# Gate matmuls of a recurrent branch: other order, all banks, a fifth weight slot, and attention low parts on another engine

**Profiler page.** One profiled execution on the slowest core, in us unless ns is written; L12 is line 12 of the kernel. 1 busy time (PEld: TensorE's weight loads), 2 busy tenths in 40 slices (PEclk: granted clock), 3 DMA queues, 4 the chain that ended last, 5 costly groups with the idle time before them and its releaser, 6 DMA issues.

```text
span 1347.5 us, 24036 instructions
## 1 busy us (share of the span) xinstructions
PE 1334.7 (99%) x8393; PEld 1237.0 (92%) x8393; DVE 1058.8 (79%) x1656; ACT 811.5 (60%) x1218; POOL 137.0 (10%) x134
## 2 busy tenths in 40 slices
PE   9999999999999999999999999999999999999997
PEld 8999989999999999999999899998888888888886
DVE  6769879876666664456698799758999999999987
ACT  5466577435333333343666684358888888888885
POOL 3200012002000000000000030021012012022010
PEclk9999999999999999999999999999999999999999
DMA  7533354445444444444533444586999999999993
GB/s 259 182 120 97 108 172 141 147 142 178 145 148 142 140 141 142 143 140 147 154 109 107 160 151 152 158 347 239 410 395 394 399 387 375 398 383 373 403 355 140
DMA packets 83258, 297.21 MB, mean 221 GB/s; under 512 B 9568, under 2 KB 11104, under 8 KB 83168
## 3 DMA queue, kind: packets, MB, share of 16 engines
q1 hardware_dynamic: 77904, 278.19, 58.4%
q0 software_dynamic: 5120, 17.67, 4.4%
q10 hardware_dynamic: 144, 0.14, 0.0%
HBM read 284.45 MB, written 11.51 MB: 220 GB/s over the span
## 4 chain that ended last, share of the span: by engine, by line
PE 92%; DVE 4%; ACT 2%; DMA 2%; issue 0%; SPq 0%; DVEq 0%; ACTq 0%
PE ps L1498 19%; PE ps L1500 18%; PE ps L1499 18%; PE ps L1837 10%; PE ps L1841 10%; PE ps L1838 10%; DVE wlo L946 1%; DMA raw<-w_mix 1%; PE ps L1598 1%; PE ps L1873 1%; PE ps L1661 1%; PE ps L1574 1%; DVE whi L952 1%; PE ps L1614 1%; PE ps L1828 0%; ACT whi L550 0%
## 5 line engine op out<-in xcount | busy, mean ns | idle before, releaser
L946 DVE TENSOR_TENSOR wlo<-raw,whi 128x1024 fp32r<-128x1024 f32 x230 | 284.6, 1238 | 125.1 <-ACT whi L550 116.5
L1026 DVE TENSOR_TENSOR mwlo<-mraw,mwhi 128x1024 fp32r<-128x1024 f32 x290 | 343.7, 1221 | 30.3 <-ACT mwhi L550 25.7
L550 ACT ACTIVATE mwhi<-mraw 128x1024 fp32r<-128x1024 f32 x290 | 303.9, 1061 | 57.0 <-PE ps L1841 54.6
L550 ACT ACTIVATE whi<-raw 128x1024 fp32r<-128x1024 f32 (+1 forms) x208 | 216.8, 1045 | 197.1 <-DMA raw<-w_mix 122.2
L1498 PE MATMUL ps<-xuh,whi 128*128 128x336 f32 x576 | 183.2, 318 | 1.4 <-DVE xul L957 1.4
L1499 PE MATMUL ps<-xul,whi 128*128 128x336 f32 x576 | 181.3, 315 | 0.0
L1500 PE MATMUL ps<-xuh,wlo 128*128 128x336 f32 x576 | 181.2, 315 | 0.0
L1498 PE MATMUL ps<-xnh,whi 128*128 128x336 f32 (+1 forms) x544 | 174.3, 320 | 0.8 <-DVE wlo L946 0.8
L1500 PE MATMUL ps<-xnh,wlo 128*128 128x336 f32 (+1 forms) x544 | 170.8, 314 | 0.0
L1499 PE MATMUL ps<-xnl,whi 128*128 128x336 f32 (+1 forms) x544 | 170.7, 314 | 0.0
L1837 PE MATMUL ps<-mwhi,xeh 128*128 128x512 f32 x384 | 152.7, 398 | 0.2 <-ACT xeh L550 0.2
(11 more groups left out here) (332 smaller groups left out, 2563.6 us busy)
## 6 DMA issues: line engine op xcount, KB each, us to landing
mraw<-w_moe SPq DMA_DIRECT2D x292, 512.0 KB, 8.5
raw<-w_mix SPq DMA_DIRECT2D x159, 512.0 KB, 3.5
raw<-w_ffn SPq DMA_DIRECT2D x72, 512.0 KB, 3.5
tok_d<-xt POOLq DMA_DIRECT2D x6, 224.0 KB, 3.3
ysum_d<-zero POOLq DMA_DIRECT2D x3, 448.0 KB, 11.3
ysum<-ysum_d POOLq DMA_DIRECT2D x3, 448.0 KB, 10.0
o_y<-nt SPq DMA_DIRECT2D x8, 160.0 KB, 1.9
kc<-kc_in POOLq DMA_DIRECT2D x2, 512.0 KB, 6.0
```

The lines of the kernel that those rows point to most:

```text
L550: return nc.scalar.activation(out, in_, ACT.Copy)
L946: v.tensor_tensor(wlo[c % RING][:, :, :], raw[c % RING][:, :].rearrange("p (k n) -> p k n", n=P), f32(whi[c % RING][:, :, :]), ALU.subtrac ...
L1026: v.tensor_tensor(mwlo[q % MRING][:, :, :], mraw[q % MRING][:, :].rearrange("p (k n) -> p k n", n=512), f32(mwhi[q % MSPLIT][:, :, :]), AL ...
```

**Old kernel.**

| | before |
|---|---|
| median of 3 runs | 1349.04 us (1348.24 to 1350.71) |
| the profiled execution's own time | 1349.42 us |
| its span in the profile | 1347.5 us |
| PE busy (matmuls) | 1334.7 us, 99% |
| PEld busy (weight loads) | 1237.0 us, 92% |
| DVE busy (VectorE) | 1058.8 us, 79% |
| ACT busy (ScalarE) | 811.5 us, 60% |
| POOL busy (GpSimd) | 137.0 us, 10% |
| share of PE in the chain that ended last | 92% |
| granted TensorE clock, mean | 0.998 |

**Task.**

```python
z = rmsnorm(x) @ w_in                       # q, k, v, xr, yr, two merge gates
att = attention(q, k, v, caches, sinks)
xc = conv4(xr)
xb = xc.reshape(b, l, 16, 80)               # 16 blocks of 80 columns
r = sigmoid(einsum(xb, w_a) + b_a)          # "gates": block-diagonal products
i = sigmoid(einsum(xb, w_i) + b_i)
a = exp(-8 * r * softplus(-lam))
h = linear_scan(a, sqrt(1 - a*a) * i * xc)
rec = h * gelu(yr)
x += (sigmoid(ga) * (att @ w_att_proj) + sigmoid(gr) * (rec @ w_rec_proj)) @ w_out
```

**Patch.** In the PE program each pair first makes its five whole products and then the four groups of half-row products; the outputs of successive pairs go round all eight banks; ScalarE evacuates output 4 first, then 0 to 3. The fifth gate chunk of each layer has a slot of its own in SBUF and is loaded right behind the fourth. VectorE splits only five of eight tiles of every second gate chunk. The low parts of the attention output move from eight GpSimd instructions to two of VectorE behind the last low part of Y's weights.

```diff
+C_SIDE = C_G + 4
+GATE_ORDER = (4, 0, 1, 2, 3)
+def places(c):
+    return c - sum(c > b + C_SIDE for b in BASE)
+def slot(c):
+    return RING if c - C_SIDE in BASE else places(c) % RING
...
+        raw_at = [10752 + 4096 * i for i in range(RING)] + [114368]
+        def gate_bank(pair, i):
+            return ps[(5 * pair + i + 2) % 8]
...
 # sync engine
+                stream(w_mix[l], c0, first, C_SIDE)
+                sy.dma_start(raw[RING][:, :], w_mix[l, C_SIDE]).then_inc(raw_loaded[RING], 16)
+                for j in range(C_SIDE + 1, C_SIDE + 8):
+                    sy.wait_ge(pe_chunk, c0 + j - RING + (j > C_SIDE + RING))
+                    sy.dma_start(raw[slot(c0 + j)][:, :], w_mix[l, j]).then_inc(raw_loaded[slot(c0 + j)], 16)
+                stream(w_mix[l], c0, C_SIDE + 8, n)
...
 # gpsimd
-                pool.wait_ge(o_evac, NU * (l + 1))
-                for k in range(KD):
-                    pool.wait_ge(att_hi, 2 * l + k // 4 + 1)
-                    pool.tensor_tensor(attl[:, k, kept(l)], qkx[:, k, kept(l)], atth[:, k, kept(l)].bitcast(F32), ALU.subtract).then_inc(att_lo, 1)
...
 # scalar engine
-                for j in range(N_G):
...
+                for pair in range(N_G // 2):
+                    merge_gates(2 * pair)
...
+                    for i in GATE_ORDER:
+                        if i == 4:
+                            act.wait_ge(edges_mm, 3 * (N_G // 2 * l + pair) + 2)
+                        if i == 0:
+                            act.wait_ge(edges_mm, 3 * (N_G // 2 * l + pair) + 3)
+                        if i == 2:
+                            act.wait_ge(pe_chunk, c0 + C_G + 2 * pair + 2)
+                        nc.scalar.activation(dst[:, t, :], gate_bank(pair, i)[:, 0:C], ACT.Sigmoid,
...
+                    merge_gates(2 * pair + 1)
...
 # vector engine
-                    hi_lo(c0 + C_G + j + 2)
+                    hi_lo(c0 + C_G + j + 2, 5 if j % 2 and j + 2 < N_G else 8)
...
                 lo(c0 + C_Y + 9)
+                for half in range(2):
+                    part = slice(4 * half, 4 * half + 4)
+                    ve.wait_ge(att_hi, 2 * l + half + 1)
+                    v.tensor_tensor(attl[:, part, kept(l)], qkx[:, part, kept(l)], f32(atth[:, part, kept(l)]), ALU.subtract).then_inc(att_lo, 4)
                 inputs(0, K1)
...
 # tensor engine
                 for pair in range(N_G // 2):
-                    for i in range(3):
...
-                        gate_in(c, i, i, half, start=True)
-                    gate_edges((c, 0, 1, False, True), (c, 1, 0, False, False), half)
-                    gate_edges((c, 2, 3, False, False), (c + 1, 3, 2, True, False), half).then_inc(edges_mm, 1)
-                    gate_in(c + 1, 3, 3, half)
-                    gate_in(c + 1, 4, 4, half, start=True)
-                    pe.wait_ge(edges_mm, N_G // 2 * l + pair + 1)
-                    gate_edges((c, 1, 2, False, True), (c, 2, 1, False, True), half).then_inc(pe_chunk, 1)
-                    gate_edges((c + 1, 3, 4, False, True), (c + 1, 4, 3, False, True), half).then_inc(pe_chunk, 1)
+                    for i in range(5):
+                        if i == 0:
+                            pe.wait_ge(lo_done, c + 1)
+                        if i == 3:
+                            pe.wait_ge(lo_done, c + 2)
+                        pe.wait_ge(xc_split, KR * l + 5 * half + i + 1)
...
+                        gate_in(pair, c + i // 3, i, i, half, start=True)
+                    gate_edges(pair, (c, 1, 2, False, False), (c, 2, 1, False, False), half).then_inc(edges_mm, 1)
+                    gate_edges(pair, (c + 1, 3, 4, False, False), (c + 1, 4, 3, False, True), half).then_inc(edges_mm, 1)
+                    pe.wait_ge(edges_mm, 3 * series + 1)
+                    gate_edges(pair, (c, 0, 1, False, True), (c, 1, 0, False, True), half).then_inc(edges_mm, 1)
+                    pe.wait_ge(edges_mm, 3 * series + 2)
+                    gate_edges(pair, (c, 2, 3, False, True), (c + 1, 3, 2, False, True), half).then_inc(pe_chunk, 2)
```

More of the change, by code:

```diff
@@ L89, with loads @@
 QUARTER = (T - META) // 4
+def places(c):
+    return c - sum(c > b + C_SIDE for b in BASE)
+def slot(c):
+    return RING if c - C_SIDE in BASE else places(c) % RING
+def loads(c):
+    return 16 * (BASE.index(c - C_SIDE) + 1 if c - C_SIDE in BASE else places(c) // RING + 1)
 ATT_UNITS = [("A", 0), ("A", 1), ("A", 2), ("B", 0), ("B", 1), ("A", 3)] + [("B", u) for u in range(2, 8)] +\
@@ L139, in build_step @@
         x = at("x", [P, KD, T], F32, 0)
-        raw = [at(f"raw{i}", [P, CH], F32, 10752 + 4096 * i) for i in range(RING)]
-        wlo = [at(f"wlo{i}", [P, 8, P], F32R, 10752 + 4096 * i) for i in range(RING)]
-        whi = [at(f"whi{i}", [P, 8, P], F32R, 27136 + 4096 * i) for i in range(RING)]
+        raw_at = [10752 + 4096 * i for i in range(RING)] + [114368]
+        raw = [at(f"raw{i}", [P, CH], F32, a) for i, a in enumerate(raw_at)]
+        wlo = [at(f"wlo{i}", [P, 8, P], F32R, a) for i, a in enumerate(raw_at)]
+        whi = [at(f"whi{i}", [P, 8, P], F32R, 27136 + 4096 * i if i < RING else 118464) for i in range(RING + 1)]
         xnh = at("xnh", [P, KD, T], F32R, 43520)
@@ L258, in build_step @@
         x_loaded = [sem(f"x_loaded{i}") for i in range(4)]
-        raw_loaded = [sem(f"raw_loaded{i}") for i in range(RING)]
+        raw_loaded = [sem(f"raw_loaded{i}") for i in range(RING + 1)]
         mraw_loaded = [sem(f"mraw_loaded{i}") for i in range(MRING)]
@@ L359, in _, with stream, mix @@
             sy.dma_start(cst[:, 0:256], consts_in[:, 0:256]).then_inc(consts_loaded, 16)
[L361 to L370, removed]
-                    for j in range(4):
[L372 to L377, removed]
+            def stream(src, c0, first, n):
+                with sy.Fori(0, (n - first) // 4) as i:
+                    for j in range(4):
+                        c = c0 + first + j
+                        sy.wait_ge(pe_chunk, i * 4 + (c + 1 - RING))
+                        sy.dma_start(raw[slot(c)][:, :], src[i * 4 + (first + j)]).then_inc(raw_loaded[slot(c)], 16)
+            def mix(l, first, n):
+                c0 = BASE[l]
+                stream(w_mix[l], c0, first, C_SIDE)
[4 more added lines that the diff above has]
+                stream(w_mix[l], c0, C_SIDE + 8, n)
+            for j in range(2, RING):
+                sy.dma_start(raw[j][:, :], w_mix[0, j]).then_inc(raw_loaded[j], 16)
+            sy.dma_start(cst[:, 256:N_CONST], consts_in[:, 256:N_CONST]).then_inc(masks_loaded, 16)
+            sy.dma_start(misc[:, :], misc_in).then_inc(masks_loaded, 16)
+            mix(0, RING, N_MIX)
+            stream(w_ffn, N_MIX, 0, N_FFN)
+            mix(1, 0, N_MIX - RING)
             sy.wait_ge(pe_chunk, BASE[1] + C_O)
@@ L384, in _ @@
                     sy.wait_ge(pe_chunk, BASE[1] + c + 1 - RING)
-                    sy.dma_start(raw[(BASE[1] + c) % RING][:, :], w_mix[1, c]).then_inc(raw_loaded[(BASE[1] + c) % RING], 16)
+                    sy.dma_start(raw[slot(BASE[1] + c)][:, :], w_mix[1, c]).then_inc(raw_loaded[slot(BASE[1] + c)], 16)
                 sy.dma_start(mraw[j][:, :], w_moe[j]).then_inc(mraw_loaded[j], 16)
@@ L556, in hi @@
                     return
-                act.wait_ge(raw_loaded[c % RING], i * (16 * step // RING) + 16 * (c // RING + 1))
-                copy(whi[c % RING][:, :, :], raw[c % RING][:, :].rearrange("p (k n) -> p k n", n=P)).then_inc(hi_done, 1)
+                act.wait_ge(raw_loaded[slot(c)], i * (16 * step // RING) + loads(c))
+                copy(whi[slot(c)][:, :, :], raw[slot(c)][:, :].rearrange("p (k n) -> p k n", n=P)).then_inc(hi_done, 1)
             def high(n, k):
@@ L702, in _, with merge_gates @@
                 act.wait_ge(z_evac, N_IN * l + N_Q + N_MG)
-                for j in range(N_G):
-                    c = c0 + C_G + j
+                def merge_gates(j):
                     nc.scalar.activation(gates[:, 2 * j:2 * j + 2, kept(l)], gates[:, 2 * j:2 * j + 2, kept(l)], ACT.Sigmoid).then_inc(gates_ready, 1)
-                    if j % 2:
-                        act.wait_ge(pe_chunk, c + 1)
-                    if j == 2:
+                for pair in range(N_G // 2):
+                    half, gate = pair // 2, pair % 2
+                    dst, bias = (ig, "b_i") if gate else (rg, "b_a")
+                    merge_gates(2 * pair)
+                    if pair == 1:
                         act.wait_ge(kv_out_done, 16 * 5 * (l + 1))
-                    half, gate, part = j // 4, j // 2 % 2, j % 2
-                    dst, bias = (ig, "b_i") if gate else (rg, "b_a")
-                    for i in ((3, 4) if part else (0, 1, 2)):
+                    for i in GATE_ORDER:
                         t = 5 * half + i
+                        if i == 4:
+                            act.wait_ge(edges_mm, 3 * (N_G // 2 * l + pair) + 2)
                         if i == 0:
[L715 to L718, removed]
```

(66 more changed lines are left out.)

**Effect.** Run time stayed within half a per cent, down by 0.39%.

| | before | after |
|---|---|---|
| median of 5 runs | 1349.98 us | 1344.15 us (1343.29 to 1345.43) |
| ratio to before, 95% interval | | 0.9961 (0.9951 to 0.9972) |
| the profiled execution's own time | 1349.42 us | 1344.15 us |
| its span | 1347.5 us | 1342.2 us |

What follows compares the result with a forecast made beforehand. TensorE, busy for 99% of the span, was taken to bound the stretch where the change acts. Sum: 1349.0 − 3.2 (switches) − 0.6 (removed waits) + 0.3 (new waits) = 1345.5 us, range 1342.8 to 1348.4.

Steps and rivals of the forecast that it cites:

- fewer switches between whole and half-row products: Gate stages, both layers: 16 switches between product kinds go, each costing TensorE about 0.2 us, saving 3.2 us.
- the waits that went: Second layer: TensorE waits 1.2 us in four places for low parts of weights; 0.6 us counted as removed.
- 0.3 us of new waits: Attention projection: VectorE is nearly full and TensorE arrives 1.6 us earlier, so 0.3 us of waiting is allowed.
- the way to a slower kernel: Projection weights' low parts come 3 us late per layer: 2 us slower, about 1351 us; chance of over 0.2% slower 0.09.
- the contention of GpSimd with VectorE: Attention low parts: some 3 us on VectorE about equals what contention took (cast 1.40, not 0.68 us); load roughly unchanged.
- the slot of the fifth gate chunk: Gates: lets the third pair's first chunk land a pair earlier; named ahead of the 0.6 us of removed waits.

**Why the prediction held, and which term was too small.**

The change made the kernel 0.39% faster, 1344.15 us after against 1349.98 us before, ratio 0.9961 (0.9951 to 0.9972). The prediction was 1345.5 us, 3.5 us below the time it started from, with a range of 1342.8 to 1348.4 us; the traces show 5.1 us saved in the gate and Y stages. That the forecast time lies nearer to the measured one than the forecast saving does is luck: the prediction started from the median of three runs, 1349.04 us, and over five runs the kernel before took 1349.98 us.

**Main cause: fewer switches between whole and half-row products, kept because weights and banks were there in time.** A switch is a change from whole 128 x 128 products to half-row ones or back. The prediction said that each costs TensorE 0.2 us and that 16 of them go: 3.2 us. With two switches per pair put back and nothing else changed, the two gate stages grew from 19.3 to 21.0 us each, 3.3 us in all, and the kernel took 1347.13 us, 3.0 us more. This term was right, and so was its reading: the gap is at the switch itself, two starts of 0.25 to 0.28 us in place of 0.16 us, with no engine waited for. The Trainium skill says under "Key Properties" of "TensorEngine Tiling (Array Packing)" that changing the tiling mode drains TensorE. The traces fit this: the weight load, which otherwise starts with the matmul in front of it, starts at the switch only 0.25 us after it; the drain itself is in no record.

**Too small: the waits that went.** The prediction took 0.6 us of removed waits, half of the 1.2 us that the list of waits showed for the second layer. The runs show three times as much: both gate stages of before, 21.5 and 21.8 us, are 1.3 us longer together than two of 21.0 us with the same four switches and no waits, and the second layer's Y stage lost another 0.5 us. Two readings failed there. The first layer was not counted, though by the same distances its gates had waits of 0.3 us (at their end) and 0.2 us. And the list counts only time in which no matmul is recorded as running; by distance between starts, the longest wait in the second layer's gates cost 0.42 us over a switch and not 0.34 us, the one in its Y stage 0.46 us and not 0.31 us.

**Did not come: 0.3 us of new waits.** The prediction feared that VectorE, with about 3 us of attention low parts, would be late for the attention projection. The low parts did take 3.02 us, but that stage is as long as before (29.4 and 29.1 us against 29.4 and 29.2), and its one wait is 0.29 us where it was 0.37. So the way to a slower kernel, both layers losing some 3 us there, did not open.

**Held, and of little weight: the contention of GpSimd with VectorE.** The prediction set the 3 us on VectorE against the slowing of its casts and left nothing of it in the sum but that allowance. With the low parts put back on GpSimd the casts took 1.41 us again in place of 0.69 us, yet the kernel took 1344.61 us, not measurably more than 1344.15 us. The Trainium skill, "GPSIMD Engine Reference", section "Architecture", says that GpSimd's SBUF ports are shared with VectorE; the traces agree in that VectorE's operations lengthen just while GpSimd's run, and they show as well that it cost TensorE little here: with the low parts on GpSimd the second layer's Y stage was 0.3 us longer, the first layer's no longer at all.

**Told too lightly: what the slot and the banks are for.** The prediction named the slot of the fifth gate chunk as a part of the 0.6 us. With the ring of four slots kept and all else changed, the kernel took 1349.14 us, ratio 0.9995 (0.9985 to 1.0004): TensorE waited for weights at the pair ends, 0.9 us at the first such wait, and the gate stages were 21.6 and 21.3 us long, against 19.3. About 0.4 us of that wait come from the shorter pair, and 0.5 us from the new order itself, which frees a pair's first chunk one group of half-row products later. With all pairs in banks 2 to 6 the gate stages were 20.2 and 20.3 us long, as the next pair waited for ScalarE, and the kernel took 1345.54 us. The parts do not add up: taken out one at a time (order, slot, banks, low parts) they give back 3.0, 5.0, 1.4 and 0.5 us of the time, the last two within the spread of the runs, 9.9 us of a gain of 5 to 6. The order saves the switches; slot and banks keep that saving from turning into waits.

Not tried: the order alone on the kernel before, the slot alone, or VectorE's split of all eight tiles in place of five, so what the smaller split gives is not shown.

**What to carry to other kernels.**

On a saturated TensorE, group matmuls by their row shape: count the switches between shapes, read the cost of one from the distances between starts, and multiply. Before trusting such a saving, ask what the shorter stage then outruns (here the weight loads and the evacuation of banks) and which buffers the new order frees later, since it is kept only as far as those keep pace. Size waits of TensorE by distances between starts, in every layer, and not by the list of waits alone.

**What was not expected of the hardware.**

A matmul behind a switch is delayed twice, itself by about 0.1 us (0.25 to 0.28 us behind its forerunner in place of 0.16) and the one behind it by as much again. GpSimd's attention low parts took 12 us, four times VectorE's 3.02 us for the same, and while they ran, VectorE's cast of 128 x 1024 took twice its time (1.41 against 0.69 us) but a subtraction of two such tensors only half as much again (1.82 against 1.23 us), and a copy out of PSUM kept its 0.50 us.
